# How the stages of an encoder-layer kernel meet: weights loaded under the last down products, first index queries within the projections, gate rows from memory, tokens first

## The edit

- `BIG` lives through stages 1 and 2. Weight groups 0 to 4 of stage 2 lie in it, and GpSimd loads them when the last gate and up product of stage 1 is done, ahead of the last eight down products. Stage 2 loads only groups 5 to 8, with the key-cache pieces behind 6, 7 and 8.
- Stage 2: SP loads tokens and table of tile 0 ahead of all constants; the four copies of the cached values become 16 of a quarter each, one behind every second key-cache piece.
- The index key of a tile is copied straight to `IKT` in SBUF (a copy more on ScalarE, one block less in `AT`), and `IKT`, `iqT`, `IW` and `DIAG` live from before stage 2 on. At the end of stage 2 SP loads the queries and head weights of the first two tiles of stage 3 (`first_queries`), ahead of the stores of the states, and GpSimd makes their `DIAG` (`first_diagonal`). The fence leaves these out.
- Gate rows 2 and 3 are transposed in stage 1, in a step `"gr"` just ahead of the last eight down products, and stored by SP to `gate_scratch`; stages 3 and 4 load them as a broadcast, five transfers each. The `"rows"` step of stage 4 and the block at the start of stage 3 are gone.
- Stage 3: SP begins with `KT` and `V`, with gate rows, `LNG` and `LNB` behind tile 3; `IKT` and the first two queries are no longer loaded; the waits of TensorE on keys and values are per group of four tiles; setting the ones in `V` moves from GpSimd to VectorE.
- Stage 4: SP loads the first nine token tiles ahead of everything else in its queue; GpSimd loads only weights.

```diff
-def fence(c):
+def fence(c, keep=()):
+    names = [name for name in tk.sems if name not in keep]
...
     if which == 1:
-        o.append(("m", 5))
+        o += [("m", 5), ("gr", 0), ("gr", 1)]
     o += [("d", 9 + i) for i in range(8)]
...
+def gate_rows(c, e, GB, i, name):
+    hit = c.tk.hit
+    e.dma_start(out=GB[:, 0, :], in_=c.GR[i][0:1, :].partition_broadcast(128)).then_inc(*hit(name, 0, 16))
+    for b in range(4):
+        e.dma_start(out=GB[32 * b:32 * b + 32, 1, :], in_=c.GR[i][1 + b:2 + b, :].partition_broadcast(32)).then_inc(*hit(name, 1 + b, 16))
...
         def sp(e):
+            if which == 2:
+                for t in range(9):
+                    e.dma_start(out=H[:, 13 + t, 0:1024], in_=x_bf[t * 128:(t + 1) * 128, :]).then_inc(*hit(s + "_xb%d" % ((t > 0) + (t > 3)), t, 16))
...
             for st in order:
+                if st[0] == "gr":
+                    i = st[1]
+                    e.wait_ge(*at(s + "_gq", (i, 1)))
+                    e.dma_start(out=c.GR[i], in_=GROW[i][0:5, :]).then_inc(*hit(s + "_gst", i, 16))
...
+                if st[0] == "d" and st[1] == 9 and which == 1:
+                    e.wait_ge(*at(s + "_b", (1, NFC - 1, 1)))
+                    for g in range(5):
+                        e.dma_start(out=c.BIG[:, g * 4096:(g + 1) * 4096], in_=A["w_inP"][g]).then_inc(*hit("sw_w%d" % g, 0, 16))
...
+                elif k == "gr":
+                    e.wait_ge(*at(s + "_mod", 5))
+                    for half in range(2):
+                        e.wait_ge(*(at(s + "_ye", (8, half)) if st[1] == 0 else at(s + "_gq", (0, half))))
+                        for q in range(4):
+                            ins = e.transpose(pY[half][0:5, q * 128:(q + 1) * 128], c.MODT[:, (5 + 3 * st[1]) * 8 + half * 4 + q, :], c.identf[:])
+                        ins.then_inc(*hit(s + "_gg", (st[1], half)))
...
+def first_queries(c, e, r):
+    hit, t = c.tk.hit, TILES[r]
...
+    e.dma_start(out=c.iqT[r][:].rearrange("p a b -> p (a b)"), in_=c.ATS[t][:, 1024:1536]).then_inc(*hit("c_iq%d" % r, ("q", r), 16))
+    e.dma_start(out=c.IW[r][:], in_=c.IWS[t]).then_inc(*hit("c_iq%d" % r, r, 16))
...
         def sp(e):
+            load(e, 0)
             for i, (dst, src) in enumerate(((LC, "lnc1"), (GC, "gc"), (CMASK, "cmask"), (ACOS, "acos"), (ASIN, "asin"))):
                 e.dma_start(out=dst[:], in_=A[src]).then_inc(*hit("b_cn", i, 16))
             for b in range(4):
                 e.dma_start(out=S0[b][:], in_=A["sret"][b].rearrange("h k v -> k h v")).then_inc(*hit("b_s0", b, 16))
-            for t in range(2):
-                load(e, t)
+            load(e, 1)
...
-                        e.copy(out=AT[t % 2][:, 8:13, :], in_=TQ[:, 0:5, :]).then_inc(*hit("b_a1", t))
+                        e.copy(out=c.IKT[:, t, :], in_=TQ[:, 4, :]).then_inc(*hit("b_ik", t))
+                        e.copy(out=AT[t % 2][:, 8:12, :], in_=TQ[:, 0:4, :]).then_inc(*hit("b_a1", t))
...
-            for b in range(4):
-                e.dma_start(out=c.CVS[b], in_=A["cv"][b]).then_inc(*hit("sw_cv", b, 16))
...
+                if k == "p" and st[1] % 2 == 0 and 2 <= st[1] < 34:
+                    b, q = (st[1] - 2) // 8, (st[1] - 2) // 2 % 4
+                    e.dma_start(out=c.CVS[b][q * 512:(q + 1) * 512, :], in_=A["cv"][b][q * 512:(q + 1) * 512, :]).then_inc(*hit("sw_cv", (b, q), 16))
```

More of the change, by code:

```diff
@@ L215, in ffn_order @@
         if f == 9:
-            o += [("m", 2), ("rows",)] if which == 1 else [("rows",)]
+            o += [("m", 2), ("rows",)] if which == 1 else []
     for i in range(9):
@@ L358, in pool @@
                 nxt += 1
-            for t in range(4):
+            for t in range(4 if which == 1 else 0):
                 xload(e, t, H[:, 13 + t, 0:1024])
@@ L363, in pool @@
                 nxt += 1
-            for t in range(4, 9):
+            for t in range(4, 9 if which == 1 else 4):
                 xload(e, t, H[:, 13 + t, 0:1024])
@@ L501, in dve @@
                     if i == 0:
-                        e.wait_ge(*at(s + "_gb", 3))
+                        e.wait_ge(*(at(s + "_gb", 3) if which == 1 else at(s + "_gb", 4)))
+                    if i == 10 and which == 1:
+                        e.wait_ge(*at(s + "_gst", 1))
                     if i >= 2:
@@ L604, in pe @@
                     for half in range(2):
+                        if i == 9 and which == 1:
+                            e.wait_ge(*at(s + "_gq", (1, half)))
                         if i > 0:
                             e.wait_ge(*at(s + "_ye", (i - 1, half)))
-                        else:
+                        elif which == 1:
                             e.wait_ge(*at(s + "_gb", 2 + half))
+                        elif half == 0:
+                            for u in (7, 8):
+                                e.wait_ge(*at(s + "_xmD" if by_vector(u) else s + "_xmA", u))
                         if i in (0, 9) and half == 0:
@@ L623, in ffn_stage @@
         pool(nc.gpsimd)
-        fence(c)
+        fence(c, keep=["sw_w%d" % g for g in range(5)] if which == 1 else ())
 def second_order():
@@ L1381, in pe @@
         def pe(e):
-            for half in range(2):
-                for q in range(4):
-                    kk = half * 4 + q
-                    ins = e.transpose(P[half][0:5, 0, q * 128:(q + 1) * 128], c.MODT[:, 40 + kk, :], c.identf[:])
-                ins.then_inc(*hit("c_gt", half))
-            for i in range(4):
-                kind, half = i // 2, i % 2
-                e.wait_ge(*(at("c_gr", half) if i < 2 else at("c_gb", i - 2)))
-                e.matmul(P[i % 2][:, 0, :], lhsT=c.SEL[:, kind, :], rhs=grow[:, half * 512:(half + 1) * 512],
-                         start=True, stop=True).then_inc(*hit("c_gm", i))
             zfree = None
+            loaded = set()
             def weigh(x):
@@ L1454, in pe @@
                             e.wait_ge(*at("c_nb4", 0))
-                            for i in range(5):
+                        for i in range(t // 4 + 1):
+                            if i not in loaded:
+                                loaded.add(i)
                                 e.wait_ge(*at("c_kt%d" % i, ("v", min(4 * i + 3, 16))))
```

96 lines of the change are left out of this document (55 added, 41 removed).

## The program it belongs to

```python
mod = silu(c) @ w_cond + b_cond
sh1, sc1, gt1, sh2, sc2, gt2, sh3, sc3, gt3 = split(mod, 9)
x = LN(ALPHA*x + 0.5*(1+gt1) * SwiGLU1(x*(1+sc1)+sh1))          # D 1024, hidden 2816
h = x*(1+sc2)+sh2
rq,rk,rv,rg, aq,ak,av, iq,ik,iw = split(h @ w_in)               # 4168 columns
o_ret = head_norm(retention(rq, rk, rv, state)) * silu(rg)
score = sum_h iw[h] * relu(iq[h] . ik / 8)                       # 8 index heads, one shared key
idx   = top_k(score, 256)                                        # among chunk-causally admissible keys
o_att = softmax(aq . k[idx] / 8) @ v[idx]                        # 8 heads of 64
x = LN(ALPHA*x + (1+gt2) * [o_ret | o_att] @ w_out)
x = LN(ALPHA*x + 0.5*(1+gt3) * SwiGLU2(x*(1+sc3)+sh3))
```

## Where the time went without the edit

| | us |
|---|---|
| median of 3 runs | 2679.2 (2677.66 to 2682.34) |
| time of the profiled execution | 2670.86 |
| its span on the core shown (core 7, the slowest) | 2669.6 |
| the spans of the 8 cores | 2632.3 to 2669.6 |
| stage 1 (first SP issue of the next stage) | 0 to 613.9 |
| stage 2 | 613.9 to 1133.2 |
| stage 3 | 1133.2 to 2111.6 |
| stage 4 | 2111.6 to 2669.6 |
| TensorE busy in the span | 2036.6 (76%) |

### Profiler output for the unedited kernel

How to read it: one execution, slowest core, us unless ns; L and a number is a source line. 1 busy time by engine, 2 the same in 40 slices (tenths; PEclk the granted TensorE clock), 3 DMA queues, 4 the chain that set the end, 5 groups by cost and what they waited for, 6 DMA issues and landing times.

```text
span 2669.6 us, 41950 instructions; the slowest of 8 cores (2632.3 to 2669.6 us)
## 1 busy us (share of the span) xinstructions
PE 2036.6 (76%) x13107; PEld 998.9 (37%) x13107; DVE 1004.6 (38%) x1852; ACT 931.3 (35%) x1562; POOL 901.5 (34%) x1499
## 2 busy tenths in 40 slices
PE   1999999980448888535677888888755199999996
PEld 1544444430224444311233334544322054544443
DVE  0312532250224444316677664245532131253224
ACT  1222411120124444315576675356643032141111
POOL 1101531061225556515444433134453300153015
PEclk9999999995779999855678786565566599999998
DMA  9676478438985658370101123711011445634402
GB/s 172 98 118 97 140 150 145 80 126 147 137 164 152 157 152 151 92 146 21 41 31 42 35 58 91 142 43 41 31 44 40 130 87 100 123 100 110 80 16 95
DMA packets 215809, 261.89 MB, mean 98 GB/s; under 512 B 121701, under 2 KB 150122, under 8 KB 214314
## 3 DMA queue, kind: packets, MB, share of 16 engines
q0 software_dynamic: 55424, 115.11, 27.6%
q1 hardware_dynamic: 160170, 144.10, 18.0%
HBM read 301.11 MB, written 77.07 MB: 142 GB/s over the span
## 4 chain that ended last, share of the span: by engine, by line
PE 51%; POOL 10%; issue 10%; DVE 8%; DMA 6%; ACT 6%; SPq 5%; another core or an unknown queue 2%; POOLq 0%; DVEq 0%; ACTq 0%
PE p_pA L575 12%; PE p_pB L581 12%; PE p_pY L615 7%; PE p_Gb L812 5%; PE p_P L1528 3%; PE p_P L1464 2%; PE p_P L1466 2%; DMA s_BIG<-w_condP 2%; SPq L765 2%; ACT s_JA L1554 2%; POOL s_XO L349 1%; PE p_Yc L1405 1%; ACT s_E L1561 1%; POOL s_Tc L1755 1%
## 5 line engine op out<-in xcount | busy, mean ns | idle before, releaser
L575 PE MATMUL p_pA<-s_BIG 128*128 128x512 bf16 (+1 forms) x1760 | 369.1, 353 | 16.7 <-ACT s_S L426 7.6
L581 PE MATMUL p_pB<-s_BIG 128*128 128x512 bf16 (+1 forms) x1760 | 363.4, 350 | 0.0
L495 DVE TENSOR_TENSOR s_H<-s_S,p_pB 128x512 bf16<-128x512 f32 (+1 forms) x220 | 133.5, 608 | 541.0 <-PE p_pB L581 531.0
L615 PE MATMUL p_pY<-s_WD,s_H 128*128 128x512 bf16 x1496 | 326.1, 379 | 5.3 <-DVE s_H L495 4.2
L426 ACT ACTIVATE s_S<-p_pA 128x512 f32<-128x512 f32 (+1 forms) x220 | 117.2, 534 | 525.2 <-PE p_pA L575 525.2
L1628 DVE TENSOR_SCALAR_CACHE_REDUCE s_JD<-s_I,s_BS 128x256 bf16<-128x256 f32 (+14 forms) x270 | 235.8, 873 | 167.3 <-POOL s_BS L1727 158.5
L812 PE MATMUL p_Gb<-s_WI,s_XMb 128*128 128x512 bf16 (+1 forms) x1224 | 269.4, 368 | 3.6 <-DVE s_XMb L982 2.9
L1554 ACT ACTIVATE s_JA<-s_I,s_BS 128x256 bf16<-128x256 f32 (+14 forms) x270 | 222.1, 822 | 133.7 <-POOL s_BS L1727 90.1
L1561 ACT ACTIVATE s_E<-p_P 128x1024 bf16<-128x1024 f32 x153 | 155.8, 1018 | 229.3 <-PE p_P L1466 157.8
L575 PEld LDWEIGHTS p_pA<-s_BIG 128*128 128x128 bf16 x1760 | 159.0, 99 | 186.4 <-issue 30.8
L581 PEld LDWEIGHTS p_pB<-s_BIG 128*128 128x128 bf16 x1760 | 160.6, 99 | 170.6 <-issue 7.8
(11 more groups left out here) (197 smaller groups left out, 2687.9 us busy)
## 6 DMA issues: line engine op xcount, KB each, us to landing
s_BIG<-f1gu POOLq DMA_DIRECT2D x44, 512.0 KB, 7.0
s_BIG<-f2gu POOLq DMA_DIRECT2D x44, 512.0 KB, 6.2
s_BIG<-w_condP POOLq DMA_DIRECT2D x36, 512.0 KB, 8.9
ct_scratch<-s_PO SPq DMA_DIRECT2D x40, 256.0 KB, 2.6
s_XR<-xin SPq DMA_DIRECT2D x17, 512.0 KB, 6.0
xs_scratch<-s_XO SPq DMA_DIRECT2D x17, 512.0 KB, 3.9
s_TAB<-k_rtab SPq DMA_DIRECT2D x17, 512.0 KB, 5.9
s_XRc<-xs_scratch SPq DMA_DIRECT2D x17, 512.0 KB, 3.7
```

The source lines that it names most:

```text
L495: e.tensor_tensor(out=H[:, st[2], s0:s0 + sn], in0=S[m % 2][:, 0:sn], in1=pB[m % 2][:, 0:sn], op=ALU.mult).then_inc(*hit(s + "_h", m))
L575: ins = e.matmul(pA[m % 2][:, 0:sn], lhsT=w[:, 0, kc, :], rhs=xmT[:, kc, s0:s0 + sn], start=(kc == 0), stop=(kc == 7))
L581: ins = e.matmul(pB[m % 2][:, 0:sn], lhsT=w[:, 1, kc, :], rhs=xmT[:, kc, s0:s0 + sn], start=(kc == 0), stop=(kc == 7))
L615: ins = e.matmul(pY[half][:, :], lhsT=H[:, f, l0:l0 + 128], rhs=WD[:, f, half * 512:(half + 1) * 512], start=(f == 0), stop=(f == NFC - 1))
```

## A guess before measuring

Stage 2 was taken to lose time to transfers, not arithmetic. The terms 12.5 - 88 + 4 + 0.7 + 2 - 8.7 = -77.5 us, from a base of 2679.2, gave 2602 us, range 2565 to 2645.

## Timing with the edit

New time over old: 0.9724, so faster.

The changed kernel takes 2611.1 us (median of 4 executions, 2603.8 to 2612.4); the kernel before, on the same chip, 2680.8. The ratio is 0.9724, 95% interval 0.9694 to 0.9754. The forecast was 2602 us, range 2565 to 2645.

The account below looks back on a forecast made before the run.

Parts of the forecast that it names:

- Start of stage 2, -88: Start of stage 2: five weights moved to stage 1 let states land at T+39 to T+41, tile 3's tokens 88 us earlier.
- The rival that the weights are not what the states wait for: Start of stage 2: states land at T+68 as before, so -88 becomes -61 and the time 2629 us; chance 0.08.
- Copies in pieces, +4: Stage 2: sixteen copy pieces hide under the tiles, only GpSimd's issues cost, +4 us; range 0 to +25.
- copies still cost: Stage 2: a third to all of the 50.5 us lost in tiles 1 to 3 come back, 2620 to 2650; chance 0.14.
- the slower case: Stage 2: each copy piece stops TensorE for its own time and the queue's; 2697 us at 6 us a piece; chance 0.04.
- Last down products, +12.5: End of stage 1: gate rows +3.4, slow clock +2.6, wait behind tile 10's residual +6.5 us; bounds +3 and +35.
- at every tile: End of stage 1: the down products wait at every tile, +35 for +12.5, giving 2624 us; chance 0.12.
- Stage 3, -1: Opening of stage 3: index-key load out (about 3 us), 1 MB of gate rows in (about 3), -1; bounds -14 and +3.
- Opening of stage 4, +2: Opening of stage 4: norm columns behind nine token loads land at about +27, first product at +33.5; bounds -14 and +4.
- -2 for the tokens on SP: Opening of stage 4 by the skill's rule: -2 us instead of +2, total 2598; one in five of the forecast's 0.47.
- Gate rows of stage 4, -8.7: Stage 4: removing the gate-row step saves a 6.0 us gap and 2.7 us of slow clock; bounds -6 and -9.
- both later borders gain: Openings of stages 3 and 4: both gain their full bound, -14 in each, giving 2573 us; chance 0.13.

## Afterwards

### Why the prediction was right, and 9 us low

- *Start of stage 2, -88.* Right, in its mechanism and, within 2 us, in each of its times. The two parts measured alone: 32.9 us for the weights, 53.9 for the copies. The rival that the weights are not what the states wait for (2629) fell: with the weights back the states land at T+70.8.
- *Copies in pieces, +4.* The cover holds, and the price was too high: tiles 3 to 16 take 1.3 us more with the pieces beside them. At the pace of the earlier trace rows the 8.4 MB are 76 us, 4.7 a piece, and not 73 and 4.6; nothing here hangs on that. Neither the rival "copies still cost" nor the slower case came up: a key-cache load beside them took 5.4 us, not 69.6.
- *Last down products, +12.5, measured +21.* This is the step that failed most, in one term. The gate rows and the slow clock came as given: the first down product starts 5.3 us behind the last up product in place of 1.0, and its first 86 matmuls take 0.230 us each for 0.218, some 5 us together for 6. The term that was too small is tile 10's residual, 6.5 us: TensorE stood 11.8 us, and ten matmuls behind that took 0.37 us each. I had the load issued 5.8 us behind the last up product, landing after 32 us, and TensorE going on 4 us later; it was issued 7.9 us behind, took 35, and TensorE went on 5.2 later. Tile 9's residual, "just in time" and so priced at nothing, was waited for 5.1 us, of which TensorE lost 1.6. Together these are 20 of the 21 us. The rival "at every tile" (2624) fell too: two of eight tiles wait on core 2, on three cores four or five, for 24 us in all at most, and the run with early residuals shows that freeing those two gives 16 us back.
- *Stage 3, -1, measured +4.5.* That the third tile's queries stand behind all keys is right, and so is that this wait ends last. The sum is loose: about 3 us out and about 3 in make nothing, not -1. The bytes were right: 9.80 MB are moved up to the third tile's start before (core 7), 10.01 after (core 2), in 53 and 57 us. Why as many bytes took longer is not shown. That 5.9 us came back with the gate and norm rows moved away shows what those 2 MB cost, not that they cost more than the index keys and norm rows that stood ahead before. The miss is also small beside the cores' differences, 1.3 to 15.1 us.
- *Opening of stage 4, +2, measured +5 on the core shown and +7.5 in the middle.* The mechanism stands: `LC` is last. It landed 28.2 us after the stage's first issue on core 2 (4.5 us of nine issues, then 23.7), 28 to 33 over the cores, where I had 27; the rest, 36.3 - 28.2 = 8.1 us, was put at 6. What cost is the order within one queue: `LC` took 23.7 us to landing behind nine loads, 3.1 ahead of them. The Trainium skill ("DMA: Bandwidth & Descriptors", "Queues, rings and completion order") says that an engine takes a queue's descriptors in ring order; the trace agrees, by these two numbers. With `LC` first and the tokens on SP, the first product came 24.3 us after the start in the middle of the cores, 28.8 before: 4.5 earlier. The Trainium skill ("DMA: Bandwidth & Descriptors", "Issuing engines are not separate DMA queues") says that issuing from several engines saves issuing time alone; by it I had -2 for the tokens on SP. The trace agrees in the direction, at twice that size.
- *Gate rows of stage 4, -8.7.* Right by the window without a gap; stage 4 in all, -3.1, is +7.5 and -8.7 within 2 us, and no clearer than the scatter of that stage.
- *The sum.* Against the profiled executions it was 16 us too good: 8.5 in stage 1, 5.5 in stage 3, 3.6 in stage 4, less 1.5 in stage 2. The time came out only 9 us above the forecast because the base, 2679.2, lay 8 us over the profiled execution; from median to median the sum was 8 us too good, 69.7 for 77.5. With one profile of before it can't be told which is nearer the truth, so the nearness is in part luck. The rival "both later borders gain" was wrong for this change, yet its gains were there to be had: about 31 us in stage 3 and 13 in stage 4, by the order of loads alone.

### What to carry to other kernels

Where a transfer is moved under other work, follow every small load that stands behind it in the same queue and ask which engine needs that load next: here one load of 8 KB cost 13 us, two of 512 KB cost 16, and a few queries of 132 KB, together with 2 MB of rows, some 30. A big copy that held up other loads cost next to nothing in pieces between which they got through; but loads spread over tiles that need their own data just in time only handed the wait on. When one tile's late load is cured, look at the next tile's before pricing the gain.

### What the runs showed that was not expected

- The same copies, 8.4 MB, cost 54 us as four loads and about 1 us as sixteen: beside the four, SP's queue got 3.4% of the engines and a key-cache load took 69.6 us; beside the pieces 5.4.
- A load can wait for bytes that nobody needs yet: in the opening of stage 3 of the changed kernel TensorE stands 43.5 us for queries behind keys and values; with the order changed and the same keys loaded it stands 9.5 us (the run with early weight groups).
- Handing five loads of 1 MB out one a tile turned two waits of 5 and 16 us into five of at most 7.6, and what stage 1 gained, 4 us, is inside its scatter; moving two residuals ahead gained 16.
